# Seven buffer slots to the end for the weight stream of a hybrid mixer block, in place of seven and then sixteen

## The diff under test

The three counts of late slots become 0, so LATE is 0, the `late` list is empty, and every entry of 1 MiB goes on through the seven slots of w_raw, to the end. The order of the stream and all arithmetic stay as they are.

```diff
-LATE_INPUT, LATE_LRU, LATE_VECTOR = 6, 2, 1
+LATE_INPUT, LATE_LRU, LATE_VECTOR = 0, 0, 0
 LATE = LATE_INPUT + LATE_LRU + LATE_VECTOR
```

## The program it belongs to

```python
def _mixer(u, ...):
    xa, ya, xb, xc, gl = jnp.split(u @ w_in, [I_YA, I_XB, I_XC, I_G], axis=-1)
    h_f, h_b = _bidir_rglru(xa, conv_w, conv_b, lru_wa, lru_ba, lru_wx, lru_bx, lru_lambda, h0_f, h0_b)
    lru_out = ((h_f + h_b).astype(u.dtype) * jax.nn.gelu(ya)) @ w_lru_out
    pool_out = _multiscale_pool(xb, rows, w_pool, pool_scale)
    four_out = _fourier_mix(xc, w_fourier)
    g_lru, g_pool, g_four = jnp.split(jax.nn.sigmoid(gl + b_gate), N_BRANCHES, axis=-1)
    merged = g_lru * lru_out + g_pool * pool_out + g_four * four_out
    return merged @ w_out, h_f, h_b

def _swiglu(u, w_ffn_in, w_ffn_out):
    gate, up = jnp.split(u @ w_ffn_in, 2, axis=-1)
    return (jax.nn.silu(gate) * up) @ w_ffn_out

# one layer; mod = silu(c) @ w_ada + b_ada gives sh1, sc1, g1, sh2, sc2, g2
    x = x + g1 * mix                      # mix from _mixer(modulated rms_norm(x))
    x = x + g2 * _swiglu(_modulate(_rms_norm(x, norm2_g[l]), sh2, sc2), w_ffn_in[l], w_ffn_out[l])
    return _rms_norm(x, norm_f_g)
```

## The kernel as it stood

| what | value |
|---|---|
| median of 3 executions | 1072.29 us |
| span of the profiled execution, slowest core (4) | 1087.0 us |
| profiled execution, spans of all cores | 1061.9 to 1087.0 us |
| PE busy | 946.3 us (87%) |
| DVE busy | 378.6 us (35%) |
| ACT busy | 296.7 us (27%) |
| DMA | 355.14 MB, mean 327 GB/s |
| stream's queue q1 | 97.2% of 16 engines' span |
| granted TensorE clock, die 0 / die 1 | 0.836 / 0.796 |

### Its profile

The page is one execution under the profiler, slowest core; times in us unless marked ns, Lnnn a source line. Parts: engine busy times, 40 slices in busy tenths (PEclk is TensorE's granted clock), DMA queues, the critical chain, the costliest instruction groups (busy, mean ns, idle before and its releaser), DMA issues.

```text
span 1087.0 us, 9718 instructions; the slowest of 8 cores (1061.9 to 1087.0 us)
## 1 busy us (share of the span) xinstructions
PE 946.3 (87%) x3778; PEld 446.1 (41%) x3778; DVE 378.6 (35%) x565; ACT 296.7 (27%) x468; POOL 0.2 (0%) x4
## 2 busy tenths in 40 slices
PE   3699988999699898998999589899988888878886
PEld 0245543566466465655633233333332222212222
DVE  2542236775886697687442111200000000000001
ACT  2421124525474653752732410110000000000000
POOL 0000000000000000000000000000000000000000
PEclk7668877888788787887888678788888888888889
DMA  9999999999999999999999999999999999999996
GB/s 292 339 291 277 290 279 315 331 340 340 323 344 328 340 331 328 346 308 341 340 311 344 342 325 346 342 336 344 333 346 342 336 344 344 332 343 344 343 334 212
DMA packets 54194, 355.14 MB, mean 327 GB/s; under 512 B 6020, under 2 KB 6661, under 8 KB 12805
## 3 DMA queue, kind: packets, MB, share of 16 engines
q1 hardware_dynamic: 52710, 352.17, 97.2%
q10 hardware_dynamic: 1440, 2.36, 0.7%
HBM read 353.98 MB, written 0.52 MB: 326 GB/s over the span
## 4 chain that ended last, share of the span: by engine, by line
DMA 44%; PE 43%; DVE 7%; issue 3%; ACT 2%; SPq 1%; DVEq 0%; ACTq 0%
PE bank L643 23%; DMA late_raw<-in_stream 22%; DMA w_raw<-in_stream 19%; PE bank L699 4%; PE bank L678 3%; DMA w_raw<-in_small 3%; PE bank L679 3%; PE bank L681 3%; DVE w_raw L1076 2%; PE bank L789 2%; PE bank L720 2%; PE bank L640 1%; PE bank L777 1%; DVE xcv_even L1173 1%; PE bank L721 1%
## 5 line engine op out<-in xcount | busy, mean ns | idle before, releaser
L1076 DVE SCALAR_TENSOR_TENSOR w_raw<-w_raw,c_row 128x2048 f32<-128x2048 f32 x64 | 145.1, 2285 | 64.2 <-DMA w_raw<-in_stream 64.2
L851 ACT ACTIVATE turned<-bank 128x512 f32<-128x512 f32 x66 | 39.3, 597 | 460.2 <-PE bank L643 386.2
L643 PE MATMUL bank<-w_raw,own_u 128*64 128x512 f32 x424 | 122.6, 722 | 7.6 <-DVE own_u L1226 3.1
L643 PE MATMUL bank<-late_raw,v_f 128*64 128x512 f32 x392 | 112.6, 713 | 16.8 <-DMA late_raw<-in_stream 9.4
L678 PE MATMUL bank<-u_hi,w_hi 128*128 128x512 f32 (+1 forms) x256 | 102.0, 399 | 19.6 <-DVE w_lo L1068 9.7
L643 PE MATMUL bank<-w_raw,c_cols 128*64 128x512 f32 x256 | 81.8, 781 | 27.8 <-DMA w_raw<-in_stream 27.8
L699 PEld LDWEIGHTS bank<-const,turned 128*128 128x128 f32 x512 | 74.1, 224 | 59.3 <-issue 58.9
L643 PE MATMUL bank<-w_raw,v_f 128*64 128x512 f32 x312 | 89.5, 708 | 9.9 <-ACT turned L851 6.2
L679 PE MATMUL bank<-u_lo,w_hi 128*128 128x512 f32 (+1 forms) x256 | 92.8, 380 | 0.0
L1123 DVE TENSOR_TENSOR hid<-silu_f,bank 128x256 f32<-128x256 f32 x11 | 4.6, 421 | 246.7 <-PE bank L699 246.7
L699 PE MATMUL bank<-const,turned 128*128 128x64 f32 x512 | 82.4, 313 | 1.5 <-issue 1.5
(11 more groups left out here) (188 smaller groups left out, 850.3 us busy)
## 6 DMA issues: line engine op xcount, KB each, us to landing
w_raw<-in_stream SPq DMA_DIRECT2D x225, 1024.0 KB, 15.7
late_raw<-in_stream SPq DMA_DIRECT2D x94, 1024.0 KB, 33.2
w_raw<-in_small SPq DMA_DIRECT2D x36, 256.0 KB, 13.9
x_all<-in_x_all SPq DMA_DIRECT2D x4, 1536.0 KB, 23.6
gate_w<-in_gate_weights ACTq DMA_DIRECT2D x8, 256.0 KB, 8.4
late_raw<-in_stream SPq DMA_DIRECT2D x1, 512.0 KB, 35.7
late_raw<-in_stream SPq DMA_DIRECT2D x2, 256.0 KB, 26.8
const<-in_const SPq DMA_DIRECT2D x1, 420.0 KB, 20.0
```

What stands on the lines that cost most here:

```text
L643: ins = pe.matmul(bank[half, p % 2, :], rows, raw(entry, i * PW, PW), start=k < 2, stop=k >= last_k - 1)
L851: act.activation(turned[:, p % 2, :], bank[:, p % 2, :], ACT.Copy).then_inc(evacuated, 1)
L1076: dve.scalar_tensor_tensor(src, src, 1.0, c_row[:, :], ALU.mult, ALU.mult, accum_out=mod2[:, a - G1, t:t + 1]).then_inc(ada_v_done, 1)
```

## A guess before measuring

The prediction took the weight stream's DMA to bound the kernel where the change acts. It added 4.5 us for the mixer's end and 1.5 us near 543 us, 6 us in all, forecasting 1078.5 us, range 1072 to 1087 us.

## On the chip

Change in run time: +0.79%.

With seven slots to the end the kernel takes 1082.49 us (median of 13, 1073.09 to 1102.85); the kernel before, run beside it, takes 1073.05 us. The ratio is 1.0079, 95% interval 1.006 to 1.0098: slower by about 8.5 us. The ratio compares the fast executions of both alone; the two medians, over all executions, lie 9.4 us apart.

A forecast was written before the change was run, and what follows sets the result against it.

The forecast's parts named there:

- Bound by the stream's DMA: Late part, where the change acts: the stream's DMA sets the time, with a DMA share of 1.00 from 800 us.
- Fewer entries in flight cost nothing: Late part: nothing added for fewer transfers in flight, since seven slots already gave DMA share 1.00 in 300 to 400 us.
- 6 to 7 entries wait at about 696 us: End of the mixer, kernel before: landed entries waiting for TensorE, from its catching up by about 780 us and from slots.
- The second estimate: End of the mixer: sixteen slots, less 30 us to landing over 3.08 us in flight, leaves 6 waiting entries.
- Seven slots must hold about two in flight, which allows 5; 1 to 2 entries are lost, 3 to 6 us: End of the mixer: room for 5 waiting entries; transfer of 1 to 2 is lost, 3 to 6 us, never made up.
- 1.5 us more near 543 us: Near 543 us: 1.5 us added, as six free slots no longer restart the stream at once while TensorE works.
- The backlog is no more than five entries on the core that ends last: Way to no change: stream never stops, about 1073 us, or 1069 us if engines are served evenly; within 0.3%: chance 0.27.
- The sum of 6 us: Whole forecast loss: 4.5 us at the end of the mixer plus 1.5 us near 543 us.

## Looking back

### Why the prediction had the direction right, and the size of the loss too small

The main cause, shown: at the end of the mixer TensorE falls further behind the weight stream than seven slots can hold. In the kernel before 9 or 10 landed entries held slots at the worst, while 6 or 7 were in flight. Sixteen slots hold that; with seven the stream stops until slots come free, and as it bounds the kernel from there to the end, nothing gives that time back. On the slowest core of the changed kernel the 16 DMA engines were busy 0.94 of 540 to 700 us, against 0.99 to 1.00 on the cores of the kernel before: 9.6 us lost, for a measured 8.5 us (ratio 1.0079, interval 1.006 to 1.0098, of a time of 1073.05 us). With 16 useless matmuls added before the first lru panel, on one chip, seven slots took 1.0076 of the time of the kernel before and sixteen 1.0009, with DMA shares of 0.93 and 1.00 on core 1 at the same clock.

- "Bound by the stream's DMA." It held. In 750 to 1050 us the changed kernel moved 102.35 MB and the kernel before 102.32 MB, both with a DMA share of 1.00, and TensorE waited for landings in between. The Trainium skill, "HBM Reference", Specifications (TRN2), gives about 358 GB/s for each of two cores that stream from one HBM domain; these two rows agree in kind and are a little lower, 341 GB/s.
- "Fewer entries in flight cost nothing." It held in the late part. Time from issue to landing fell from about 33 to 19.7 us at the same rate, and with sixteen slots up to the feed-forward part's entry 40 and seven behind it the ratio was 0.9988 (0.9952 to 1.0025).
- "6 to 7 entries wait at about 696 us." For the kernel before this held: on its slowest core 8 entries had landed at 696 us, against 1 after catching up, so 7 were there to catch up; the worst came just behind, with 9. The second estimate, sixteen slots less 30 us to landing over 3.08 us, took a median of 540 to 720 us; at the worst 7 were in flight, which leaves 9. In the changed kernel the place was another. On its slowest core, granted 0.90 in 650 to 700 us against 0.76 before, TensorE soon caught up, and the stop came in 590 to 640 us, during the lru panels and the first entries of out: 11 entries taken where 18.1 can come. The wait for norm2, read as the peak, cost 0.3 us there.
- "Seven slots must hold about two in flight, which allows 5; 1 to 2 entries are lost, 3 to 6 us." This is the step that failed. The 7 entries are those still to catch up; the slot of the entry that TensorE is reading is not free either, and the sum left it out. Seven slots less two in flight and one being read leave four. On the slowest core of the changed kernel 7.1 entries more than the one there at 579.1 us would have waited at 635 us, so 7.1 - 4 = 3.1 entries or 9.6 us are lost. The measured loss is also 9.6 us; that the two agree so closely is luck, as at 637.4 us, when the next slot came free, the count is 58.3 / 3.08 - 11 = 7.9. Two in flight were roughly right and a little short: with two the DMA share was 0.91, with three 0.97, with one 0.70, and of the about 9 us lost in 580 to 660 us 3.2 us fell where two were in flight and 4.7 us where only one was.
- "1.5 us more near 543 us." It was nothing or nearly so. Both kernels have a dip where the late part begins: 0.91 and 0.98 in 540 to 560 us of the kernel before (1.1 us), 0.96 in 500 to 540 us of the changed one (1.6 us), each on its slowest core.
- "The backlog is no more than five entries on the core that ends last." I gave this as the way to no change, and left out what decides it, TensorE's clock in just this stretch. In one execution of the changed kernel core 1, granted 0.72 in 585 to 645 us, had a DMA share of 0.85 and ended at 1080.1 us; core 3, granted 0.93, had 0.99 and ended at 1067.7 us. On a chip where all cores were at 0.91 to 0.94 in 540 to 700 us, the same kernel was slower by only 1.0012 (0.9995 to 1.003). With sixteen slots the stream did not depend on it: in the profile before all eight cores were granted 0.76 or 0.77 in 540 to 700 us, and the shares were 0.99 to 1.00.

The sum of 6 us was therefore made of 4.5 us that should have been 9.6 us on a core with a low clock, and of 1.5 us that should have been about nothing. The part of the clock rests on cores and chips compared with each other; no run set the clock. That seven slots lose where sixteen do not, once the lag is large, does not rest on that: both were run with the added matmuls on one chip. That less lag loses less with seven slots is again a comparison across cores and chips.

### What to carry to other kernels

A stream that bounds a kernel needs slots for the entry being read, the worst backlog behind it and what keeps the DMA engines busy, here two to three in flight. It needs them only until its reader has caught up: the nine late slots paid only around the end of the mixer. How many pay depends on the clock. With sixteen slots 5 or 6 entries had landed at the worst on cores granted 0.91 to 0.94, 8 or 9 at 0.80 to 0.84, and 9 or 10 at 0.76. Three late slots were as good as nine within the measurement (ratio 1.0013, 0.9982 to 1.0045), on a chip with six cores at 0.93 or 0.94, but one of the two at 0.82 still lost 5 us. Find the backlog by counting, in each stretch, what the reader takes and what the stream can bring, over the whole run-up and not at the most visible wait, and count the entry being read. Size it for the core with the lowest clock, since that one can set the time of all eight.

### What the runs showed of the hardware that was not expected

- In 585 to 645 us of the changed kernel's slowest core 2.0 transfers of 1 MiB were in flight on average, between none and four, with 287 GB/s and a share of 0.85. With just two in flight the share was 0.91, with three 0.97. The seven-slot stream in 750 to 1050 us, with about 19.7 / 3.08 = 6.4 in flight, gave 341 GB/s, and about 33.9 / 3.08 = 11, with sixteen slots, no more. A transfer alone took about 5 us to land, where a full stream lands one every 3.08 us.
- Cores of one die need not have the same clock. In 600 to 620 us of the changed kernel core 0 was granted 0.81, between the two levels of 1.2 and 2.4 GHz, and core 2 1.00, 2.4 GHz, each with TensorE busy for most of the 20 us (cores 1 and 3 for 17.4 and 16.4 us):

```profile
core 0: us, PE busy (x) PEld busy (x) DVE busy (x) ACT busy (x) POOL busy (x), PEclk, DMA share, GB/s
...
600.00:620.00 20.00, 17.44 (x75) 7.02 (x71) 0.85 (x2) 3.42 (x11) 0.00 (x0) 0.81 0.99 311
```

```profile
core 2: us, PE busy (x) PEld busy (x) DVE busy (x) ACT busy (x) POOL busy (x), PEclk, DMA share, GB/s
...
600.00:620.00 20.00, 15.46 (x82) 7.30 (x84) 2.54 (x6) 3.98 (x12) 0.00 (x0) 1.00 1.00 330
```

  The Trainium skill, "TensorE: Matmul & The Clock Gate", Part 1: The HAM clock gate, states that a peak-current limit takes a whole die to 13/16 of the clock once three of its cores run dense matmuls. The value agrees with the 0.81; that the whole die has it at once does not agree with these two rows.
